# Routing logits from raw, turned sums, a split router product, and low parts on GpSimd

## What was changed

The last down unit of a feed-forward now uses the ordinary pair of split buffers. The tenth down unit and the first unit of the next projection take the ones set aside, and the low part of that projection's second unit is made after the first two sums. The multiplication by the final norm's weights moves from VectorE to GpSimd. In the router the sums `h` are turned without their scale, tile 0 ahead of the last quarter of the out projection; the router takes two products for each of eight chunks (one with both halves of the router's weights side by side) where it took three, and the inverse root is applied as the scale of the exponential. GpSimd makes the low token parts in two steps each, where VectorE made them in one. The gather of the first half is split around the first two expert units.

```diff
@@ -245,13 +245,14 @@
         affT = late[0:NE, 1:4, :]
-        logitsT = late[0:NE, 0, :]
+        logitsT = late[0:2 * NE, 0, :]
...
         wrH, wrL = (wkr_r[:, :, NE * i:NE * i + NE] for i in range(2))
+        wrHL = wkr_r[:, :, 0:2 * NE]
@@ -296,22 +297,23 @@
         LAST_DOWN = [ffn_u[L] + 3 * FFN_STEPS - 1 for L in range(2)]
-        SECOND = [proj_u[1][1], U2["c1"]]
-        paired = [n for n in range(NU) if n not in LAST_DOWN + SECOND]
+        TENTH_DOWN = [n - 1 for n in LAST_DOWN]
+        FIRST = [proj_u[1][0], U2["c0"]]
+        paired = [n for n in range(NU) if n not in TENTH_DOWN + FIRST]
         asideH = [view(3072, SLOT, split=True), view(10752, SLOT, split=True)]
         downL = view(8704, SLOT, split=True)
-        secondL = [[view(c, SLOT // 2, split=True) for c in (5632, c1)] for c1 in (14336, 2048)]
+        firstL = [[view(c, SLOT // 2, split=True) for c in (5632, c1)] for c1 in (14336, 2048)]
...
             c = slice(c0, c0 + width)
-            if n in LAST_DOWN:
+            if n in TENTH_DOWN:
                 return (asideH[0], downL)[lo][:, c]
-            if n in SECOND and not lo:
+            if n in FIRST and not lo:
                 return asideH[1][:, c]
-            if n in SECOND:
+            if n in FIRST:
                 c = c0 % (SLOT // 2)
-                return secondL[SECOND.index(n)][c0 // (SLOT // 2)][:, c:c + width]
+                return firstL[FIRST.index(n)][c0 // (SLOT // 2)][:, c:c + width]
             return (wH, wL)[lo][:, paired.index(n) % 2, c]
@@ -349,7 +351,7 @@
         TILED = {"tr": 4 * NT, "act": KD * NT, "dve": KD * NT, "rest": NT}
-        BY_TILE = ("mix1", "attn")
+        BY_TILE = ("mix1", "attn", "ffn2")
         tok_hi, tok_lo = sem("tok_hi"), sem("tok_lo")
@@ -439,7 +441,7 @@
-        MIX_BANKS, ATTN_BANKS = (0, 1, 2, 3), (2, 3, 4, 5)
+        MIX_BANKS, ATTN_BANKS, ROUTE_BANKS = (0, 1, 2, 3), (2, 3, 4, 5), (2, 3, 4, 5)
         PAIRS = (6, 7, 0, 1, 2, 3, 4, 5)
@@ -694,6 +696,12 @@
+            pool.wait_ge(wfin_in, 16)
+            for i in range(2 * NT):
+                pool.wait_ge(ffn_out[1], i + 1)
+                pool.tensor_tensor(piece(tok, i), piece(h, i), wfin[:, 512 * (i % 2):512 * (i % 2) + 512], ALU.mult)\
+                    .then_inc(fin["w"], 1)
             def halved(a):
@@ -750,6 +758,14 @@
             gate_weights(3)
+            for t in range(NT):
+                pool.wait_ge(nrm["rstd"], norm_at("ffn2", "rstd", t + 1))
+                whole = (gate_lo, gate_hi)[t][:, :, :].rearrange("p a b -> p (a b)")
+                pool.tensor_scalar(whole, h[:, t, :], rstd[:, t:t + 1], None, ALU.mult).then_inc(tok_lo, 1)
+                pool.wait_ge(tok_lo, 2 * t + 1)
+                pool.wait_ge(tok_hi, t + 1)
+                pool.tensor_tensor(tokL[t], whole, tokH[t].bitcast(F32), ALU.subtract).then_inc(tok_lo, 1)
@@ -979,9 +995,9 @@
                 silu(n + 3, 0)
+                high(FIRST[L])
                 hidden_high(FFN_STEPS, 0)
-                high(LAST_DOWN[L] + 1)
-                high(LAST_DOWN[L] + 2)
+                high(FIRST[L] + 1)
@@ -1196,22 +1212,28 @@
-            squares("ffn2", h, None, wo_add[2])
             def token_high(t):
...
-            token_high(0)
-            evac_norm("ffn2", ROW["ffn2"])
+            for i in range(2 * NT):
+                if i == 3:
+                    evac_tile("ffn2", ROW["ffn2"], 1, ROUTE_BANKS)
+                act.wait_ge(wo_add[2], i + 1)
+                square(h, i, i, piece(tok, i)).then_inc(nrm["sq"], 1)
+                if i == 1:
+                    root("ffn2", 0, 1)
+                    token_high(0)
+                    evac_tile("ffn2", ROW["ffn2"], 0, ROUTE_BANKS)
+            root("ffn2", 1, 3)
+            preload(ACT.Exp)
+            for t in range(NT):
+                act.wait_ge(ro_v, 2)
+                act.activation(aff[:, t, :], bank[1][:, NE * t:NE * t + NE], ACT.Exp, bias=nmax[:, 2 + t:3 + t],
+                               scale=rstd[:, t:t + 1], accum_out=rsum[:, t:t + 1]).then_inc(ro_e, 1)
             token_high(1)
-            preload(ACT.Exp)
-            act.wait_ge(ro_v, 1)
-            for t in range(NT):
-                act.activation(aff[:, t, :], bank[1][:, NE * t:NE * t + NE], ACT.Exp, bias=nmax[:, t:t + 1],
-                               accum_out=rsum[:, t:t + 1]).then_inc(ro_e, 1)
             for part in range(2):
@@ -1320,19 +1342,42 @@
-            def out_part(i, a_, last=False):
+            def out_part(i, a_):
...
                 for t, half in [(t, half) for t in range(NT) for half in range(2)]:
-                    for a in range(2) if last else (a_,):
-                        k, c = 2 * i + a, slice(P * t, P * t + P)
-                        mm = passes(bank[4 + 2 * t + half][:, :], (mH[:, k, c], mL[:, k, c]),
-                                    [x_[:, a, 512 * half:512 * half + 512] for x_ in w], k == 0, k == KD - 1)
-                    if last and 2 * t + half < 3:
-                        mm.then_inc(rows, 1)
+                    k, c = 2 * i + a_, slice(P * t, P * t + P)
+                    mm = passes(bank[4 + 2 * t + half][:, :], (mH[:, k, c], mL[:, k, c]),
+                                [x_[:, a_, 512 * half:512 * half + 512] for x_ in w], k == 0, False)
                 if a_ == 1:
                     mm.then_inc(w_used, 1)
+            def turn_sums(t, b):
+                pe.wait_ge(wo_add[2], 2 * t + b // 2 + 1)
+                if t:
+                    pe.wait_ge(nrm["dve"], norm_at("ffn2", "dve", 2 * b + 2))
+                for j in range(2):
+                    k = 2 * b + j
+                    mm = pe.transpose(b2(ROUTE_BANKS[b])[:, j, P * t:P * t + P], h[:, t, P * k:P * k + P], ident[:, :])
+                mm.then_inc(nrm["tr"], 1)
+            def last_out():
+                n = wout2_u[3]
+                w = [rows_of(t[:, n % 2, :]) for t in (wH, wL)]
+                for t, half in [(t, half) for t in range(NT) for half in range(2)]:
+                    if (t, half) == (1, 1):
+                        for b in range(4):
+                            turn_sums(0, b)
+                    for a in range(2):
+                        k, c = 6 + a, slice(P * t, P * t + P)
+                        mm = passes(bank[4 + 2 * t + half][:, :], (mH[:, k, c], mL[:, k, c]),
+                                    [x_[:, a, 512 * half:512 * half + 512] for x_ in w], False, a == 1)
+                    mm.then_inc(rows if 2 * t + half < 3 else w_used, 1)
+                for b in range(4):
+                    turn_sums(1, b)
@@ -1749,7 +1794,7 @@
                 if i == 3:
-                    out_part(3, 1, last=True)
+                    last_out()
                 else:
@@ -1757,18 +1802,21 @@
-            transposes("ffn2", h)
-            normed("ffn2")
             pe.wait_ge(thin_parts, 6)
             for k in range(KD):
-                chunk_ready(k)
-                mm = passes(bank[0][0:NE, 0:S], (wrH[:, k, :], wrL[:, k, :]), x_part(k), k == 0, k == KD - 1)
+                pe.wait_ge(nrm["dve"], norm_at("ffn2", "dve", KD + k + 1))
+                one = (bank[0][0:2 * NE, 0:S], wrHL[:, k, :], xH[:, k, :])
+                two = (bank[0][0:NE, 0:S], wrH[:, k, :], xL[:, k, :])
+                for i, (o, l, r) in enumerate((one, two) if k < KD - 1 else (two, one)):
+                    mm = pe.matmul(o, l, r, start=k == 0 and i == 0, stop=k == KD - 1 and i == 1)
             mm.then_inc(ro_mm, 1)
...
             for t in range(NT):
-                mm = pe.transpose(bank[1][:, NE * t:NE * t + NE], logitsT[:, P * t:P * t + P], ident[0:NE, 0:NE])
-            mm.then_inc(ro_tr, 1)
-            pe.wait_ge(ro_v, 4)
+                for i in range(2):
+                    mm = pe.matmul(bank[1][:, NE * t:NE * t + NE], logitsT[:, P * t:P * t + P],
+                                   ident[0:2 * NE, NE * i:NE * i + NE], start=i == 0, stop=i == 1)
+                mm.then_inc(ro_tr, 1)
+            pe.wait_ge(ro_v, 5)
             for t in range(NT):
@@ -1778,10 +1826,10 @@
-            def gather(part_):
+            def gather(part_, ks=range(KD)):
                 pe.wait_ge(sel_ok, 2 * part_ + 2)
-                for k in range(KD):
+                for k in ks:
                     for t in range(NT):
@@ -1790,8 +1838,8 @@
-            pe.wait_ge(tok_lo, 2)
-            gather(0)
+            pe.wait_ge(tok_lo, 4)
+            gather(0, range(4))
             for e in range(NE):
@@ -1811,6 +1859,8 @@
                         mm.then_inc(e_used, 1)
+                        if e == 0 and half == 0 and u < 2:
+                            gather(0, (2 * u + 4, 2 * u + 5))
                     if e == 0 and half == 0:
@@ -1852,7 +1902,7 @@
                 dve.wait_ge(w_hi, n + 1 if i is None else i * RING + (n + 1))
-                ends = (0, SLOT // 2, SLOT) if n in SECOND else (0, w.stop)
+                ends = (0, SLOT // 2, SLOT) if n in FIRST else (0, w.stop)
```

(54 more changed lines are left out.)

## The program it belongs to

```python
# end of the first block, start of the second
h = h + (jax.nn.silu(gu[..., :D_FF]) * gu[..., D_FF:]) @ w_down[i]
...
x = rms_norm(h, norm_final)
h = _rms_norm(x, attn_norm_w)
z = jnp.einsum('btd,dc->btc', h, w_in)
...
# end of the second block
x = x + jnp.einsum('btc,cd->btd', merged, w_out)
h2 = _rms_norm(x, ffn_norm_w)
return x + _expert_choice_moe(h2, router_w, expert_w_gate, expert_w_up, expert_w_down)

def _expert_choice_moe(h, router_w, w_gate, w_up, w_down):
    capacity = CAPACITY_FACTOR * t // N_EXPERTS            # 32
    logits = jnp.einsum('btd,de->bte', h, router_w).astype(jnp.float32)
    affinity = jax.nn.softmax(logits, axis=-1)
    gate, idx = lax.top_k(jnp.swapaxes(affinity, 1, 2), capacity)
    xe = jax.vmap(lambda hb, ib: hb[ib])(h, idx)
    hidden = jax.nn.silu(xe @ w_gate) * (xe @ w_up)        # per expert, 1024 -> 2048
    ye = (hidden @ w_down) * gate[..., None]               # 2048 -> 1024, added back by idx
```

## Where the time went without the edit

| measure | value |
|---|---|
| median of three runs | 1871.87 us (1869.86 to 1872.16) |
| profiled execution | 1871.27 us, span 1869.5 us |
| TensorE busy | 1471.5 us, 79% |
| VectorE / ScalarE / GpSimd busy | 641.2 / 522.5 / 106.3 us |
| chain that ended last | PE 45%, DMA 44%, DVE 6%, ACT 3% |
| VectorE low part of a 1 MB unit | 124 times, mean 2290 ns |
| DMA in the slices from 982 us to 1823 us | 426 to 429 GB/s |
| granted TensorE clock, mean | 0.888 |

### Its profile

One profiled execution on the slowest core, in us unless ns is written; L12 is line 12 of the kernel. 1 busy time (PEld: TensorE's weight loads), 2 busy tenths in 40 slices (PEclk: granted clock), 3 DMA queues, 4 the chain that ended last, 5 costly groups with the idle time before them and its releaser, 6 DMA issues.

```text
span 1869.5 us, 25450 instructions
## 1 busy us (share of the span) xinstructions
PE 1471.5 (79%) x10904; PEld 991.3 (53%) x10910; DVE 641.2 (34%) x1088; ACT 522.5 (28%) x868; POOL 106.3 (6%) x139
## 2 busy tenths in 40 slices
PE   8999999999999998999886656666555656655665
PEld 7888999887999988887742112111211111111121
DVE  5675444576544557777540000000000000000000
ACT  6445443644434475556430000000000000000000
POOL 0161000011000001032000000000000000000000
PEclk9999999999999999999898788777888777777777
DMA  9533555444455544322599999999999999999997
GB/s 272 163 130 134 184 190 188 159 136 136 158 180 188 185 147 144 112 95 91 195 389 427 428 428 426 429 427 428 427 428 428 427 428 428 426 428 427 428 427 328
DMA packets 138708, 542.05 MB, mean 290 GB/s; under 512 B 10109, under 2 KB 103506, under 8 KB 113906
## 3 DMA queue, kind: packets, MB, share of 16 engines
q1 hardware_dynamic: 138392, 540.46, 73.7%
q0 software_dynamic: 48, 0.13, 0.0%
q10 hardware_dynamic: 170, 0.04, 0.0%
HBM read 539.56 MB, written 1.05 MB: 289 GB/s over the span
## 4 chain that ended last, share of the span: by engine, by line
PE 45%; DMA 44%; DVE 6%; ACT 3%; issue 1%; ACTq 0%; SPq 0%; DVEq 0%
DMA ew<-in_expert_w_up_dram 15%; DMA ew<-in_expert_w_gate_dram 15%; DMA ew<-in_expert_w_down_dram 14%; PE bank L1238 12%; PE bank L1239 11%; PE bank L1240 11%; PE bank L1809 3%; DVE wL L1857 2%; ACT wH L772 2%; PE bank L1834 1%; PE bank L1259 1%; PE bank L1418 1%; PE bank L1672 1%; PE bank L1438 1%; PE bank L1427 1%
## 5 line engine op out<-in xcount | busy, mean ns | idle before, releaser
L1809 PE MATMUL bank<-ew,xeT 128*32 128x512 f32 x2048 | 347.4, 815 | 223.5 <-DMA ew<-in_expert_w_up_dram 122.1
L1857 DVE TENSOR_TENSOR wL<-ring,wH 128x2048 fp32r<-128x2048 f32 (+1 forms) x124 | 283.9, 2290 | 216.7 <-ACT wH L772 216.4
L1809 PEld LDWEIGHTS bank<-ew,xeT 128*32 128x32 f32 x2048 | 65.6, 130 | 489.3 <-DMA ew<-in_expert_w_up_dram 205.0
L1238 PE MATMUL bank<-xH,wH 128*128 128x256 f32 x1040 | 301.3, 290 | 0.6 <-DVE xL L1902 0.4
L772 ACT ACTIVATE wH<-ring 128x2048 fp32r<-128x2048 f32 (+1 forms) x124 | 236.5, 1907 | 223.0 <-PE bank L1240 223.0
L1239 PE MATMUL bank<-xL,wH 128*128 128x256 f32 x1040 | 296.1, 285 | 0.0
L1240 PE MATMUL bank<-xH,wL 128*128 128x256 f32 x1040 | 296.0, 285 | 0.0
L1834 PE MATMUL bank<-ew,tok 128*32 128x256 f32 x2048 | 170.7, 492 | 104.7 <-DMA ew<-in_expert_w_down_dram 97.8
L1238 PEld LDWEIGHTS bank<-xH,wH 128*128 128x128 f32 x1040 | 201.2, 193 | 9.2 <-issue 7.2
L1239 PEld LDWEIGHTS bank<-xL,wH 128*128 128x128 f32 x1040 | 201.3, 194 | 0.9
L1240 PEld LDWEIGHTS bank<-xH,wL 128*128 128x128 f32 x1040 | 201.2, 194 | 0.0
(11 more groups left out here) (344 smaller groups left out, 1845.7 us busy)
## 6 DMA issues: line engine op xcount, KB each, us to landing
ew<-in_expert_w_gate_dram SPq DMA_DIRECT2D x64, 2048.0 KB, 46.0
ew<-in_expert_w_up_dram SPq DMA_DIRECT2D x64, 2048.0 KB, 46.1
ew<-in_expert_w_down_dram SPq DMA_DIRECT2D x63, 2048.0 KB, 46.0
ring<-in_w_gate_up_dram SPq DMA_DIRECT2D x44, 1024.0 KB, 5.1
ring<-in_w_down_dram SPq DMA_DIRECT2D x22, 1024.0 KB, 4.8
ring<-in_w_in_dram SPq DMA_DIRECT2D x22, 1024.0 KB, 5.3
ring<-in_w_out_dram SPq DMA_DIRECT2D x12, 1024.0 KB, 4.9
ring<-in_w_in_fox_dram SPq DMA_DIRECT2D x10, 1024.0 KB, 10.5
```

The lines of the kernel that those rows point to most:

```text
L1238: pe.matmul(out, lh, rh, start=start, stop=False)
L1809: mm = pe.matmul(bank[half][32 * j:32 * j + 32, :], xeT[:, k, CAP * e:CAP * e + CAP], w_[:, m, 512 * j:512 * j + 512], start=(k == 0), sto ...
L1857: op = dve.tensor_tensor(split_part(n, 1, c0, c1 - c0), ring[:, slot(n), c0:c1], split_part(n, 0, c0, c1 - c0).bitcast(F32), ALU.subtract)
```

## A guess before measuring

Expert weights' DMA was taken to bound the kernel from about 911 us, a nearly always busy TensorE before. Terms -3.0 + 0.3 - 1.9 = -4.6 us gave 1867.3 us, range 1863.8 to 1870.6 us.

## Timing with the edit

The kernel needs nearly the same time, 0.47% less.

The changed kernel took 1862.19 us in the median of five runs (1861.2 to 1864.48) against 1871.88 us for the kernel before (1869.86 to 1872.35): ratio 0.9953, interval 0.9940 to 0.9967. That is 9.7 us less by the medians and 8.8 us by the ratio. A second comparison of the same two kernels gave 1863.36 against 1870.24 us, ratio 0.9967 (0.9955 to 0.9979), or 6.2 us by the ratio and 6.9 us by the medians.

A forecast was written before the change was run, and what follows sets the result against it.

The forecast's parts named there:

- the term for the two feed-forward ends: At the feed-forward ends TensorE waits 1.5 and 2.3 us for the first scaled tile; half of 3.8 us, 1.9 us, was counted.
- the DMA of the expert weights sets the time behind 911 us: From about 911 us to the end, expert weights' DMA runs near 428 GB/s, with one real hole of about 3.5 us.
- the filled hole: At 956 to 962 us, an earlier first expert unit fills the DMA hole of about 3.5 us, winning 3 us.
- a later release of the last slots: Turning tile 0 ahead of the last quarter frees the last slots up to 1 us later; 0.3 us was charged.
- the step behind it: At the router, fewer products, two VectorE low parts gone, early turning and half a gather start the first unit 3.5 to 4 us earlier.
- The strongest way to a slower kernel: GpSimd's token steps between root and gather, 6.4 us; at twice that the gather starts some 3 us later, about 1875 us.

## Afterwards

### Why the prediction was right in direction and too small

The forecast was 1867.3 us, 4.6 us less than before, with a range of 1863.8 to 1870.6 us. Measured were 1862.19 us, below that range. The direction was right, and the term for the two feed-forward ends was half of what they gave; falls of TensorE's clock, which the sum left out, make up much of the rest.

The main cause of the measured gain is that three places each give about 2 us. TensorE's wait of 1.5 us at the first feed-forward end is gone. The wait at the second is 1.4 us instead of 2.3, and the clock no longer falls behind it. The first expert unit starts 2.0 to 2.2 us earlier, 1.9 us of it because only half of the first gather still stands ahead of it. Eight traces agree on this when they are cut into stages by marks that all kernels share (the kernel before, the changed kernel twice, each half of the change alone, and three kernels with zero products added to keep TensorE busy). From the second layer's first load to the second block's first load, the three traces with the old ends took 305.33 to 305.38 us and the five with the new ends 303.39 to 303.42, 1.95 us less. From there to the first expert load it was 254.36 to 254.86 against 252.50 to 252.55, 1.8 to 2.4 us less, 2.0 in the means. From the last out projection's first addition to the end, 939.20 to 939.77 us with the old router and 936.94 to 937.57 with the new one, 2.35 us less in the means. About 0.2 us of that is chance: a fall of the clock ahead of the gather lasted longer in two of the three old traces and in one of the four new ones, and between traces alike in it the difference is 2.1 to 2.3 us. The sum is 6.1 to 6.3 us. A repeated comparison gave 0.9967, 6.2 us of 1870.24. With the ends alone changed the ratio was 0.9976 and with the router alone 0.9993, 4.5 and 1.3 us, together 5.8; the interval of the second, 0.9983 to 1.0002, includes no gain, so there the traces carry the argument.

The other 3 us or so of the first comparison's 9.7 are not shown to belong to the change. In its pair of profiles 4.6 us came from the differential attention, whose code is the same, where TensorE was near half clock three times before and once after (the change lost 1.7 us again ahead of it, in the first layer, where it had a fall at 71 us and the kernel before had none). The changed kernel profiled again had three falls there and took 51.35 us for the stage, against 49.01 the first time; the old code took 53.60 in one execution and 51.43 in another. With small zero products in TensorE's waits one short fall is left in either kernel, and the stage takes 48.7 us in both. So idle time is what lowers the clock there, and the two kernels so filled differ by 6.7 us. The Trainium skill, TensorE: Matmul & The Clock Gate, section "What's actually happening", says that the clock is set by how busy the engine has been, and calls the number of products that run at the slower clock "run-variable"; the executions here agree. What stays open is whether the earlier arrival tips the falls a little in the change's favour: of the four traces with the new ends and no zero products in that stage three took 48.9 to 49.0 us and one 51.4, the two with the old ends 51.4 and 53.6, and that is too few to say.

Point by point:

- The prediction said that the DMA of the expert weights sets the time behind 911 us, and that only the start of the first expert unit counts there: at 956 to 962 us the first ten loads have landed and the eleventh waits for that unit, a hole in the DMA traffic. This held. From the start of the first expert unit to the end it was 911.2 us before and 911.3 after, 910.9 to 911.3 in all traces but one; only where the hole was almost closed did it rise, to 911.8 us. As long as the hole is open, the start of that unit sets the end one for one. The hole itself agrees: in the 40 us from 4 us behind the last out projection's first addition, the idle shares of the DMA engines add up to 3.3, 4.2 and 4.1 us in the three traces with the old router and to 1.6, 0.7, 2.2 and 1.2 us in the four with the new one, 2.4 us less in the means.
- It counted 3.0 us from the filled hole less 0.3 us for a later release of the last slots, 2.7 us together. Measured: 2.1 us in the first pair, 2.35 us in the means. The last slots do come free 0.9 us later (5.8 us behind the last out projection's first addition instead of 4.9), but no idle DMA time shows there. That the size came near is in part luck, since the step behind it missed: the first unit was to start 3.5 to 4 us earlier and started 2.0 to 2.2 us earlier. The rows of both kernels show where it went. The first and last router product, the first round of top-8 (`MAX8`), the first product of the gather and the first expert unit, before:

```profile
939.80 0.28 PE L1238 MATMUL bank<-xH,wkr_r 128*16 128x256 f32 x1 [0.20 <-DVE xL L1902]
...
942.69 0.28 PE L1240 MATMUL bank<-xH,wkr_r 128*16 128x256 f32 x1
...
947.53 0.42 DVE L2515 MAX8 xeT<-xeT 16x8 f32<-16x256 f32 x1
...
954.32 0.36 PE L1788 MATMUL bank<-xeT_r,tok_r 128*128 128x256 f32 x1 [1.17 <-DVE xeT_r L2533]
...
958.33 4.07 PE L1809 MATMUL bank<-ew,xeT 128*32 128x512 f32 x36
```

  and changed:

```profile
931.29 0.28 PE L1811 MATMUL bank<-xH,wkr_r 128*32 128x256 f32 x1
...
934.32 0.41 PE L1811 MATMUL bank<-xH,wkr_r 128*32 128x256 f32 x1
...
939.96 0.42 DVE L2563 MAX8 xeT<-xeT 16x8 f32<-16x256 f32 x1
...
946.75 0.37 PE L1836 MATMUL bank<-xeT_r,tok_r 128*128 128x256 f32 x1 [1.17 <-DVE xeT_r L2581]
...
948.89 1.92 PE L1857 MATMUL bank<-ew,xeT 128*32 128x512 f32 x16
```

  The last out projection's first addition is at 930.30 and at 923.07 us. Counted from it, the last router product starts 1.1 us earlier than before, but the top-8 only 0.3 us, since from one to the other it takes 5.6 us instead of 4.8: eight small products turn the logits in 1.06 us where two took 0.29, and the root comes behind the products. The gather ahead of the first unit has 16 products instead of 32 and takes 2.1 us instead of 4.0. So turning the sums early, the 8 products and the two VectorE low parts gave 0.2 to 0.3 us together, and the split gather 1.9 us. The 16 products also take longer than the 24 did, 3.4 us against 3.2. The new path leaves TensorE waiting between the last out projection and the products, where the old one had zero products and turned the scaled sums, and in four traces of four the clock is down there. With eight zero products in those waits the 16 products took 2.1 us and the unit began 1.5 us earlier.
- The step that failed most is the term for the two feed-forward ends: half of the 3.8 us of waits in the rows, 1.9 us. They gave 3.8 to 4.3 us, as much as all of the waits or more. At both ends a shorter wait of 0.2 to 0.3 us for the low part of the hidden values is gone too. At the first end the wait of 1.5 us is gone altogether. The second low part there (348.45 to 350.73 us) holds the sum of the squares back by 1.4 us, as ScalarE has the squares at 349.3 us, but that costs TensorE nothing: it still starts products until 351.50 us and goes on with the scaled tile at 351.96. At the second end the wait fell only from 2.3 to 1.4 us, since GpSimd's weighting of the first two pieces lasts 4.6 us there, but behind the 2.3 us the clock fell in all three traces with the old end, and in none of the five with the new one. The prediction left this out. The stretches of the kernel before show it, first the wait and then the products near half clock:

```profile
657.00:659.00 2.00, 0.00 (x0) 0.00 (x0) 1.33 (x7) 1.74 (x6) 0.00 (x0) 1.00 1.07 357
659.00:661.00 2.00, 1.94 (x9) 1.95 (x10) 1.91 (x6) 1.51 (x6) 0.00 (x0) 0.54 0.37 129
661.00:663.00 2.00, 2.00 (x9) 1.71 (x9) 1.20 (x3) 2.00 (x8) 0.00 (x0) 0.60 0.00 2
```

  and those of the changed kernel over the same work:

```profile
654.66:656.66 2.00, 1.29 (x6) 0.75 (x4) 1.22 (x4) 1.02 (x3) 0.86 (x1) 1.00 0.56 104
656.66:658.66 2.00, 1.28 (x10) 1.25 (x11) 1.37 (x4) 1.53 (x5) 0.66 (x1) 1.00 1.08 384
658.66:660.66 2.00, 2.00 (x15) 1.55 (x13) 1.57 (x5) 2.00 (x9) 0.98 (x2) 1.00 0.15 46
```

  The shorter wait is worth 0.9 us of the 1.8 to 2.4. An estimate of the rest from these rows: with TensorE busy nearly throughout, the clock of 0.54 and 0.60 cost 2 x (0.46 + 0.40) = 1.7 us, and the new end has a wait of 0.5 us behind its first turned tile that the old one has not. With the 0.3 us of the hidden values that is 0.9 + 0.3 + 1.7 - 0.5 = 2.4 us. No run took these parts apart.
- The strongest way to a slower kernel was GpSimd's low parts. It did not come about. They took 2.84 + 2.34 = 5.2 us for a tile of tokens, less than the 6.4 us that the rows gave, and ended 5 us ahead of the gather.
- The range took no account of how much the clock moves the time of one and the same kernel. The kernel before alone spread over 1867.68 to 1874.54 us in 23 runs.

### What to carry to other kernels

When a wait of the matrix engine of about 2 us is in the rows, look at the granted clock of the stretches behind it before pricing it: it can cost as much again, and shortening it can return more than its own length. When a path is rebuilt with fewer products, check that what kept the engine busy in its gaps is still there; here 16 products took longer than 24 until eight zero products stood ahead of them. Count what a change gives at the point that sets the time: the router products ended 1.1 us earlier, the selection began 0.3 us earlier, and nearly all of the gain there came from moving half of the gather behind the first expert unit. And cut the span at marks that both kernels have before crediting a change: a stage with the same code differed by 4.6 us between the first two profiles, and by 2.3 us between two of the same kernel.

### What the runs showed of the hardware

- One and the same program had its clock down once in one execution and three times in another in the same 50 us, which moved that stage from 49.0 to 51.35 us. The places were the same in both: behind waits of 1.9 to 2.3 us of TensorE. The same waits were there where the clock stayed up, so such a wait can lower the clock in one execution and not in the next.
- GpSimd and VectorE slow each other. While VectorE made a low part, two pieces of the weighting took 4.59 us on GpSimd, where a piece takes 1.29 us on its own, and VectorE's low part took 2.54 us instead of 2.29. ScalarE, which squares each piece, could start on the first at 652.26 us and on the second only at 655.55 us, so nearly all of the delay fell on the second. A VectorE addition of one column right behind it took 1.24 us where the same one takes 0.16 us. The Trainium skill, GPSIMD Engine Reference, section 1, has the SBUF interfaces shared with VectorE, with contention against VectorE instructions that have two inputs in SBUF; the trace agrees, as the low part has two. The rows of VectorE in the changed kernel's timeline:

```profile
651.84 2.54 DVE L1907 TENSOR_TENSOR wL<-ring,wH 128x2048 fp32r<-128x2048 f32 x1
654.30 1.24 DVE L2059 TENSOR_TENSOR ss<-ss 128x1 f32<-128x1 f32 x1
...
661.88 0.16 DVE L2059 TENSOR_TENSOR ss<-ss 128x1 f32<-128x1 f32 x1
```
- A fall of TensorE's clock can come early in the kernel as well: near 71 us it was absent in three of the eight traces, cost about 1.7 us in three and about 3.4 us in two, while all of them run the same code there (estimates from the granted clock of each microsecond).
